# Half of a gate three slots later: moving VectorE and ScalarE work in a hybrid attention layer

## The chip, the core and the metric

The kernel runs on one core of a Trainium2 chip. The metric is the device time of one launch in microseconds (us): the median of the runs shown. TensorE multiplies matrices into PSUM, ScalarE and VectorE work element by element on PSUM and SBUF, GpSimd on SBUF. Each engine has its own queue of instructions, worked off in order, and engines wait for each other through semaphores. DMA transfers are issued from the queues of SyncE and ScalarE.

## What is computed

One layer on x (2048 tokens x 2048 features, float32), cut to what matters:

```
h = rmsnorm(x, ln_gain)
q_a,k_a,v_a,g_a, b_c,c_c,x_c,g_c, q_m,g_m = split(h @ w_in)   # 5376 columns
o_a = swa_sink_attention(q_a, k_a, v_a, ...)   # 16 heads, bands of 128 keys, 64-token chunks
o_c = short_gated_conv(b_c, c_c, x_c, conv_w)
o_m = memory_cross_attention(q_m, mem_h, ...)  # 4 heads, 256 memory tokens
mixed = concat([silu(g_a)*o_a, silu(g_c)*o_c, silu(g_m)*o_m])
out = x + mixed @ w_out
```

The piece that the change touches is `silu(g_m) * o_m`, the memory gate (GM).

## The kernel before

All dense products are float32 in three passes: each operand is split into a high part, which TensorE takes directly, and a low part (the difference), and a product is hi x hi + lo x hi + hi x lo. The tokens go in 4 groups of 512. In a group, the columns of `w_in` are worked off in blocks: KV, QM, QA0, QA1, C, X, B, GM, GC (the conv gate), then two attention gate blocks, then 4 output blocks of `w_out`. A block has 8 *slots* (KV has 4). A slot is 256 rows of weights and 24 dense matmuls of 512 columns (lines 1146 to 1148). Slots 52 to 59 are GM, 60 to 67 are GC.

For each slot, SyncE loads the weights into `raw` (4 buffers), ScalarE copies them in two halves to `w_hi` (line 501, `high`), and GpSimd subtracts for `w_lo` (line 431, `low`). `w_hi` and `w_lo` hold two slots: while TensorE works at slot s, the weights of s + 2 go into the buffers that slot s leaves.

Between the slots lies attention in 24 *units* a group (8 of memory, 16 of banded attention). A unit runs through a chain on several engines:

- scores S (TensorE, line 1237, into `ps_s` and `ps_z`), at the end of the unit's slot; they wait until the unit before has done its exponentials (`exped`);
- softmax: bias, maximum, shift (VectorE, from line 921), exponentials (ScalarE, line 614), normalising and a transpose into `blocks_t` (VectorE, lines 948 and 957);
- four DMAs from `blocks_t` to `probs_t` (SyncE, line 340);
- `pt_hi` (ScalarE, line 622) and `pt_lo` (VectorE, line 889), two slots after the scores;
- values V (TensorE, lines 1265 and 1266), three slots after the scores; then ScalarE and VectorE take the sum out (lines 638 and 901, `attention_out`, `attention_sum`).

Units 19 to 23 have their scores in slots 57, 59, 61, 63 and 64, and their values in 60, 62, 64, 66 and 67. All this is an order written out by hand: tables name the slot of each step, and within a slot each engine has a fixed order of steps. VectorE's is: evacuate the block that ends, `attention_sum`, `probs_low`, `softmax` and `turn_probs`. ScalarE's is: evacuate (the tanh), `high`, the gate's copies, `attention_out`, `probs_high`, `softmax_exp`.

A gate has four parts of 128x512, each on one PSUM bank: ScalarE writes tanh(sum/2) to `stage` (line 590); VectorE makes (tanh + 1) x sum of it and so frees the bank (line 1003); VectorE multiplies with 0.5 and the attention's output (line 1010, the *mixing*); ScalarE copies the result to `mix_hi` (line 596); VectorE subtracts for `mix_lo` (line 1016). `mix_hi` and `mix_lo` are what the output product multiplies. `stage` is used by each gate in turn: a gate's tanh waits for the low parts of the gate before.

Of the kernel before, what the change touches and what calls it, by code (L numbers as in the profile page):

```python
# [52 lines left out]
          "GM": G_M, "GC": G_C}  # L53
GATED = {"GM": (0, 3), "GC": (1, 2)}
LAST_GATES = 2
FLOW_SLOTS = KV_SLOTS + SB_SLOTS * (len(BLOCKS) - 1)
GATE_SLOT0 = FLOW_SLOTS
OUT_SLOT0 = GATE_SLOT0 + LAST_GATES * SB_SLOTS
GROUP_SLOTS = OUT_SLOT0 + 4 * SB_SLOTS
# [31 lines left out]
LAST_SLOT = {}  # L91
# [30 lines left out]
def program(nc, x, mem, ln_gain, w_in, q_norm_a, k_norm_a, sinks, conv_w, mem_ln_gain, w_mem_kv,  # L122
# [4 lines left out]
    with ctx:  # L127
# [357 lines left out]
        def _(act):  # L485
# [107 lines left out]
            def gate_high(g, m, quarter):  # L593
                for b in range(4):
                    act.wait_ge(mixed, g * 16 + m * 4 + b + 1)
                    nc.scalar.activation(mix_hi[:, 4 * quarter + b, :], stage[:, b, :],
                                         ACT.Copy).then_inc(mix_hi_ready, 1)
# [81 lines left out]
            with act.Fori(0, GROUPS) as g:  # L679
                base = g * GROUP_SLOTS + MEM_SLOTS  # L680
                for s in range(FLOW_SLOTS):
                    if s in LAST_SLOT:
                        evacuate(*LAST_SLOT[s], g, base + s + 1)
                    high((s + 2) % 4, base + s + 2)
                    if s in LAST_SLOT and LAST_SLOT[s][1] in GATED:
                        gate_high(g, *GATED[LAST_SLOT[s][1]])
                    if s in VALUES_AT:
                        attention_out(g, VALUES_AT[s])
                    if s in SPLIT_AT:
                        probs_high(g, SPLIT_AT[s])  # L690
                    if s in SCORES_AT:
                        softmax_exp(g, SCORES_AT[s])
                with act.Fori(0, LAST_GATES) as n:
                    for s in range(SB_SLOTS):
                        if s == SB_SLOTS - 1:
                            gate_tanh(g, n + 2, base + GATE_SLOT0 + n * SB_SLOTS + SB_SLOTS)
                        high((s + 2) % 4, base + GATE_SLOT0 + n * SB_SLOTS + s + 2)
                        if s == SB_SLOTS - 1:
                            gate_high(g, n + 2, n)
                with act.Fori(0, 4) as n:  # L700
                    for s in range(SB_SLOTS):
                        tile = g * TT + n + 2 + TT
                        if s == X_LOAD_S:

                            x_load(g * TT + n, x[bass.ds(((g + 1) % GROUPS) * TOK + n * P, P), :])
                        if s == RESID_S:

                            act.wait_ge(mix_lo_ready, g * 16 + 17)
                            act.wait_ge(out_stored, g * 256 + n * 64 + 1)
                            for t in range(TT):  # L710
                                act.dma_start(stage[:, t, :],
                                              x[bass.ds(g * TOK + t * P, P), bass.ds(n * 512, 512)]
                                              ).then_inc(resid_in, 16)
                        high((s + 2) % 4, base + OUT_SLOT0 + n * SB_SLOTS + s + 2)
                        if s == X_SQ_S:
                            act.wait_ge(x_in, (g * TT + n) * 16 + 16)
                            x_square(tile, xt[:, :].rearrange("p (k c) -> p k c", c=P))
                        if s in X_HIGH_AT:
                            for q in X_HIGH_AT[s]:
                                x_high(tile, q, n)  # L720
                        if s == SB_SLOTS - 1:
                            for t in range(TT):
                                act.wait_ge(bank_free[t], g * USES + n + MEM_USES + len(BLOCKS) + LAST_GATES + 1)
                                act.dma_start(out[bass.ds(g * TOK + t * P, P), bass.ds(n * 512, 512)],
                                              stage[:, t, :]).then_inc(out_stored, 16)
# [4 lines left out]
        def _(dve):  # L730
# [266 lines left out]
            def gate(g, m, quarter, units):  # L997


                for b in range(4):  # L1000
                    dve.wait_ge(tanh_ready, g * 16 + m * 4 + b + 1)

                    nc.vector.scalar_tensor_tensor(  # L1003
                        out=stage[:, b, :], in0=stage[:, b, :], scalar=1.0, in1=acc[b][:, :],
                        op0=ALU.add, op1=ALU.mult).then_inc(bank_free[b], 1)
                if units:
                    dve.wait_ge(o_ready, g * UNITS + units + 1)
                for b in range(4):
                    dve.wait_ge(bank_free[b], g * USES + m + MEM_USES + len(BLOCKS) - 1)
                    nc.vector.scalar_tensor_tensor(  # L1010
                        out=stage[:, b, :], in0=stage[:, b, :], scalar=0.5,
                        in1=ungated[:, 4 * quarter + b, :], op0=ALU.mult, op1=ALU.mult
                        ).then_inc(mixed, 1)
                for b in range(4):
                    dve.wait_ge(mix_hi_ready, g * 16 + m * 4 + b + 1)
                    nc.vector.tensor_tensor(mix_lo[:, 4 * quarter + b, :], stage[:, b, :],
                                            mix_hi[:, 4 * quarter + b, :].bitcast(F32),
                                            ALU.subtract).then_inc(mix_lo_ready, 1)
# [64 lines left out]
            with dve.Fori(0, GROUPS) as g:  # L1083
                base = g * GROUP_SLOTS + MEM_SLOTS
                for s in range(FLOW_SLOTS):
                    if s in LAST_SLOT:
                        evacuate(*LAST_SLOT[s], g, base + s + 1)
                    if s == KV_SLOTS:
                        def kv_raw():
                            dve.wait_ge(v_hi, g * 4 + 4)  # L1090
                        key_means(stage[:, 2, :], stage[:, 3, :], A_HEAD, g + 2, kv_raw)
                        key_scale(stage[:, 2, :], 8, A_HEAD, g + 2)
                    if s == K_TURN_SLOT:
                        keys_in(g)
                    if s in VALUES_AT and VALUES_AT[s] >= 8:
                        attention_sum(g, VALUES_AT[s])
                    if s in SPLIT_AT:
                        probs_low(g, SPLIT_AT[s])
                    if s in SCORES_AT:
                        softmax(g, SCORES_AT[s])  # L1100
                        turn_probs(g, SCORES_AT[s])
                    if s in SCALE_AT:
                        scale_queries(g, SCALE_AT[s])
                    if s in Q_TURN_AT:
                        turn_queries(g, *Q_TURN_AT[s])
                    if s in MEAN_AT:
                        if MEAN_AT[s] == 0:
                            memory_query_squares(g)
                        query_means(g, MEAN_AT[s])
                    if s in CONV_AT:  # L1110
                        if CONV_AT[s] == 0:
                            for b in range(4):
                                dve.wait_ge(bank_free[b], g * USES + MEM_USES + 6)
                        conv_block(g, CONV_AT[s])
                        if CONV_AT[s] == 3:
                            conv_edges(g)

                nc.vector.memset(prev_mask[:, :], 0.0).then_inc(unmasked, 1)
                with dve.Fori(0, LAST_GATES) as n:
                    gate(g, n + 2, n, UNITS)  # L1120
                with dve.Fori(0, 4) as n:
                    tile = g * TT + n + 2 + TT
                    x_norm(tile, xt[:, :])
                    x_flip(tile)
                    for q in range(4):
                        x_low(tile, q, n)
                    for t in range(TT):
                        dve.wait_ge(resid_in, g * 256 + n * 64 + 64)
                        sums_stand(dve, g * DONE + n * 3 + MEM_DONE + 3 * (len(BLOCKS) + LAST_GATES),
                                   t, base + OUT_SLOT0 + n * SB_SLOTS + SB_SLOTS)  # L1130
                        nc.vector.tensor_tensor(stage[:, t, :], acc[t][:, :], stage[:, t, :],
                                                ALU.add).then_inc(bank_free[t], 1)
# [226 lines left out]
```

## Time and profile before

| | |
|---|---|
| median of 3 runs | 2799.42 us (2799.24 to 2800.96) |
| profiled execution, first to last instruction (span) | 2796.1 us |
| TensorE matmul busy | 2744.4 us, 98% of the span |
| VectorE | 1357.8 us, 49% |
| ScalarE | 1100.4 us, 39% |
| GpSimd | 1420.2 us, 51% |

The span leaves out what a run needs before its first and after its last instruction: the median is 3.3 us above it. The matmuls overlap each other, so 98% busy does not mean 2% idle to the microsecond; where TensorE stands still is read from its waits and from the starts of its matmuls. The other engines idle about half of the time, which by itself costs nothing.

### The profile page before, as it was taken

Reading aid. Unit: us, or ns where it says so; the run is one execution under the profiler, and the core shown is the slowest. Engines: PE = TensorE matmul, PEld = TensorE weight load, DVE = VectorE, ACT = ScalarE, POOL = GpSimd, SP = SyncE. Lnnn points to the kernel's source line nnn. Section 1 sums busy time; section 2 is a strip of 40 time slices with the busy share of each in tenths; the row PEclk is TensorE's granted clock in tenths of the full one; section 3 lists DMA queues with packets and bytes.
Section 4 is the critical chain, followed back from the end, with each engine's and each line's share of the span. In section 5 each row is a group of like instructions: output and inputs, shape, how many; then the busy total and the mean of one; then the engine's idle time right before and its main releaser. Section 6 shows DMA issues by size and latency. Waiting matters only on the chain.

```text
span 2796.1 us, 39537 instructions
## 1 busy us (share of the span) xinstructions
PE 2744.4 (98%) x12859; PEld 2269.3 (81%) x12859; DVE 1357.8 (49%) x2419; ACT 1100.4 (39%) x2607; POOL 1420.2 (51%) x1034
## 2 busy tenths in 40 slices
PE   6999999999999999999999999999999999999999
PEld 4888887888888888788888888788888888878887
DVE  4345575333525556614534457632534455753335
ACT  6333434434423343524432343443433334344333
POOL 5555544444455554454445555444444555445444
PEclk9999999999999999999999999999999999999999
DMA  6323333345533333334443333233453233333354
GB/s 215 118 88 105 114 102 95 106 135 169 166 96 99 105 118 98 102 98 158 159 151 98 106 98 113 85 120 112 156 182 115 87 103 113 102 98 109 128 175 140
DMA packets 215854, 338.17 MB, mean 121 GB/s; under 512 B 17702, under 2 KB 77172, under 8 KB 212852
## 3 DMA queue, kind: packets, MB, share of 16 engines
q1 hardware_dynamic: 194644, 283.49, 32.8%
q10 hardware_dynamic: 21024, 52.44, 5.6%
q8 instruction: 88, 1.44, 0.2%
q14 instruction: 98, 0.80, 0.1%
HBM read 293.13 MB, written 17.56 MB: 111 GB/s over the span
## 4 chain that ended last, share of the span: by engine, by line
issue 55%; POOL 41%; POOLq 1%; SPq 1%; DMA 1%; PE 1%; ACT 0%; DVE 0%; ACTq 0%
POOL w_lo L431 38%; POOL q_scale L438 2%; POOLq L430 1%; POOL early L446 1%; DMA raw<-in_w_mem_kv 1%; SPq L357 1%; POOL x_scale L438 0%; PE acc L1148 0%; PE acc L1146 0%; PE acc L1147 0%; ACT ps_z L516 0%; SPq L359 0%; POOLq L477 0%; ACT w_hi L501 0%; PE ps_t L1213 0%
## 5 line engine op out<-in xcount | busy, mean ns | idle before, releaser
L431 POOL TENSOR_TENSOR w_lo<-raw,w_hi 128x512 fp32r<-128x512 f32 x964 | 1313.0, 1373 | 1327.2 <-ACT w_hi L501 1324.8
L501 ACT ACTIVATE w_hi<-raw 128x512 fp32r<-128x512 f32 x964 | 592.3, 628 | 1250.9 <-PE acc L1148 1228.6
L1146 PE MATMUL acc<-h_hi,w_hi 128*128 128x512 f32 x1792 | 705.5, 394 | 0.0
L1148 PE MATMUL acc<-h_hi,w_lo 128*128 128x512 f32 x1792 | 698.9, 390 | 0.0
L1147 PE MATMUL acc<-h_lo,w_hi 128*128 128x512 f32 x1792 | 698.8, 390 | 0.0
L1146 PE MATMUL acc<-w_hi,mix_hi 128*128 128x512 f32 x1088 | 425.8, 391 | 4.0 <-POOL w_lo L431 4.0
L1147 PE MATMUL acc<-w_lo,mix_hi 128*128 128x512 f32 x1088 | 424.2, 390 | 0.0
L1148 PE MATMUL acc<-w_hi,mix_lo 128*128 128x512 f32 x1088 | 424.1, 390 | 0.0
L1146 PEld LDWEIGHTS acc<-h_hi,w_hi 128*128 128x128 f32 x1792 | 337.1, 188 | 76.0
L1148 PEld LDWEIGHTS acc<-h_hi,w_lo 128*128 128x128 f32 x1792 | 337.0, 188 | 70.8
L1147 PEld LDWEIGHTS acc<-h_lo,w_hi 128*128 128x128 f32 x1792 | 337.2, 188 | 68.5
L1146 PE MATMUL acc<-w_hi,h_hi 128*128 128x512 f32 (+1 forms) x1024 | 379.9, 371 | 0.2 <-issue 0.2
L1148 PE MATMUL acc<-w_hi,h_lo 128*128 128x512 f32 (+1 forms) x1024 | 372.1, 363 | 0.0
L1147 PE MATMUL acc<-w_lo,h_hi 128*128 128x512 f32 (+1 forms) x1024 | 371.4, 363 | 0.0
L1146 PEld LDWEIGHTS acc<-w_hi,mix_hi 128*128 128x128 f32 x1088 | 204.8, 188 | 47.7 <-issue 3.4
L1148 PEld LDWEIGHTS acc<-w_hi,mix_lo 128*128 128x128 f32 x1088 | 204.8, 188 | 42.6
L1147 PEld LDWEIGHTS acc<-w_lo,mix_hi 128*128 128x128 f32 x1088 | 204.9, 188 | 42.3
L1148 PEld LDWEIGHTS acc<-w_hi,h_lo 128*128 128x128 f32 x1024 | 193.3, 189 | 31.1
L1146 PEld LDWEIGHTS acc<-w_hi,h_hi 128*128 128x128 f32 x1024 | 193.4, 189 | 30.5 <-issue 1.2
L1147 PEld LDWEIGHTS acc<-w_lo,h_hi 128*128 128x128 f32 x1024 | 193.5, 189 | 29.5
L775 DVE STREAM_TRANSPOSE flipped<-xt 32x512 f32<-32x512 f32 x256 | 179.9, 703 | 3.8
L1003 DVE SCALAR_TENSOR_TENSOR stage<-stage,acc 128x512 f32<-128x512 f32 x64 | 43.8, 688 | 275.6 <-ACT stage L590 275.4
(150 smaller groups left out, 2264.0 us busy)
## 6 DMA issues: line engine op xcount, KB each, us to landing
raw<-in_w_in SPq DMA_DIRECT2D x336, 512.0 KB, 3.7
raw<-in_w_out SPq DMA_DIRECT2D x130, 512.0 KB, 3.6
probs_t<-blocks_t SPq DMA_DIRECT2D x384, 64.0 KB, 2.1
xt<-in_x ACTq DMA_DIRECT2D x16, 1024.0 KB, 7.6
stage<-in_x ACTq DMA_DIRECT2D x64, 256.0 KB, 4.4
out<-stage ACTq DMA_DIRECT2D x64, 256.0 KB, 3.5
raw<-in_w_mem_kv SPq DMA_DIRECT2D x16, 512.0 KB, 8.2
ungated<-in_x SPq DMA_DIRECT2D x2, 1024.0 KB, 13.8
```

The lines of the kernel that those rows point to most:

```text
L357: sp.dma_start(first_rows(2 + tile), x[P * tile:P * tile + P, :].rearrange("p (k c) -> p k c", c=P)).then_inc(first_in[2 + tile], 16)
L430: pool.wait_ge(hi_ready, 2 * count + half + 1)
L431: nc.gpsimd.tensor_tensor(w_lo[:, at, :], raw[:, slot_mod, HALF * half:HALF * half + HALF], w_hi[:, at, :].bitcast(F32), ALU.subtract).the ...
L438: nc.gpsimd.tensor_tensor(dst, src, minus_half[:, 0:n], ALU.pow).then_inc(done, 1)
L446: nc.gpsimd.tensor_tensor(early[:, b:b + 2, :], q, q, ALU.mult).then_inc(q_squared, 1)
L501: nc.scalar.activation(w_hi[:, 2 * (slot_mod % 2) + half, :], raw[:, slot_mod, HALF * half:HALF * half + HALF], ACT.Copy).then_inc(hi_read ...
L775: last = nc.vector.transpose(flipped[32 * j:32 * j + 32, :, 32 * i:32 * i + 32], rows[32 * i:32 * i + 32, :, 32 * j:32 * j + 32])
L1003: nc.vector.scalar_tensor_tensor(out=stage[:, b, :], in0=stage[:, b, :], scalar=1.0, in1=acc[b][:, :], op0=ALU.add, op1=ALU.mult).then_inc ...
L1146: nc.tensor.matmul(dst, st[0], mv[0], start=first, stop=False)
L1147: nc.tensor.matmul(dst, st[0], mv[1], start=False, stop=False)
L1148: return nc.tensor.matmul(dst, st[1], mv[0], start=False, stop=last)
```

## The change

The gate of GM is cut in two. Its tanh and its (tanh + 1) x sum stay where they were, in slot 59. Its four mixings and four low parts on VectorE and its four copies to `mix_hi` on ScalarE stand at the end of slot 62, behind the attention work of that slot. The gates of the other blocks are as before.

```diff
+MIX_MEM_AT = 62
@@ ScalarE, slots of a group
-                    if s in LAST_SLOT and LAST_SLOT[s][1] in GATED:
-                        gate_high(g, *GATED[LAST_SLOT[s][1]])
+                    if s in LAST_SLOT and LAST_SLOT[s][1] == "GC":
+                        gate_high(g, *GATED["GC"])
                     if s in VALUES_AT:
                         attention_out(g, VALUES_AT[s])
                     if s in SPLIT_AT:
                         probs_high(g, SPLIT_AT[s])
                     if s in SCORES_AT:
                         softmax_exp(g, SCORES_AT[s])
+                    if s == MIX_MEM_AT:
+                        gate_high(g, *GATED["GM"])
@@ VectorE, def gate(g, m, quarter, units)
                         op0=ALU.add, op1=ALU.mult).then_inc(bank_free[b], 1)
+                if isinstance(m, int) and m == 0:
+                    return
+                gate_mix(g, m, quarter, units)
+
+            def gate_mix(g, m, quarter, units):
+
                 if units:
                     dve.wait_ge(o_ready, g * UNITS + units + 1)
                 for b in range(4):
@@ VectorE, slots of a group
                         if CONV_AT[s] == 3:
                             conv_edges(g)
+                    if s == MIX_MEM_AT:
+                        gate_mix(g, *GATED["GM"], 8)
```

The lines below are VectorE's queue from slot 59 on, before the change: the gate's two steps on `stage`, the low parts, then `pt_lo` of unit 19 and the softmax of unit 20 (which ends in `blocks_t`), `attention_sum` of unit 19, and the same for the next unit.

```order
L1003 SCALAR_TENSOR_TENSOR stage<-stage,acc 128x512 x4
L1009 REGISTER_ALU
L1010 SCALAR_TENSOR_TENSOR stage<-stage,ungated 128x512 x4
L1016 TENSOR_TENSOR mix_lo<-stage,mix_hi 128x512 x4
L889 TENSOR_TENSOR pt_lo<-probs_t,pt_hi 128x512
L921 TENSOR_TENSOR probs<-ps_s,bias 128x256
```

And the same place after it, where line numbers of these functions are 3 to 9 higher:

```order
L1006 SCALAR_TENSOR_TENSOR stage<-stage,acc 128x512 x4
L892 TENSOR_TENSOR pt_lo<-probs_t,pt_hi 128x512
L924 TENSOR_TENSOR probs<-ps_s,bias 128x256
L924 TENSOR_TENSOR probs<-ps_z,bias 128x256
L936 TENSOR_REDUCE neg_max<-probs 128x4
```

`pt_lo` of unit 19 and the softmax of unit 20 now stand right behind the four (tanh + 1) x sum. The eight moved instructions stand two units on, in slot 62, behind the transpose of unit 21 and `attention_sum` of unit 20, and in front of `pt_lo` of unit 21:

```order
L960 STREAM_TRANSPOSE blocks_t<-probs 128x512
L904 TENSOR_TENSOR ungated<-ps_o,ungated 64x4x64 x2
L1018 REGISTER_ALU
L1019 SCALAR_TENSOR_TENSOR stage<-stage,ungated 128x512 x4
L1025 TENSOR_TENSOR mix_lo<-stage,mix_hi 128x512 x4
L892 TENSOR_TENSOR pt_lo<-probs_t,pt_hi 128x512
L924 TENSOR_TENSOR probs<-ps_s,bias 128x256
```

On ScalarE, slot 62 after the change: the copies of slot 64's weights, `attention_out` of unit 20, the four moved copies to `mix_hi`, and then, in slot 63, the copies of slot 65's weights and `pt_hi` of unit 21.

```order
L502 ACTIVATE w_hi<-raw 128x512
L501 REGISTER_ALU
L502 ACTIVATE w_hi<-raw 128x512
L628 REGISTER_ALU
L639 ACTIVATE ungated<-ps_o 64x4x64 x2
L597 ACTIVATE mix_hi<-stage 128x512 x4
L501 ISA
L502 ACTIVATE w_hi<-raw 128x512
L501 REGISTER_ALU
L502 ACTIVATE w_hi<-raw 128x512
L623 ACTIVATE pt_hi<-probs_t 128x512
```

Before, the `mix_hi` copies stood in slot 59, between the copies of slot 61's weights and `pt_hi` of unit 19. The queues of TensorE, GpSimd and SyncE hold the same instructions in the same order as before.

## Rows read from the trace of the kernel before

**Rows 1.** TensorE over the span: stretch, length, busy (count), clock, DMA share, GB/s.

```profile
0.00:2796.10 2796.10, 2744.41 (x12859) 1.00 0.39 121
```

**Rows 2.** Waits of TensorE: us in total, times, longest.

```profile
PE ps_o L1265 <- DVE pt_lo L889: 10.9, 4, 2.7
...
PE ps_s L1229 <- DVE early L882: 6.4, 4, 1.6
...
PE ps_s L1237 <- ACT probs L614: 1.9, 2, 1.0
```

**Rows 3.** Timeline of TensorE, group 0: start, us, instruction, [idle before, releaser].

```profile
450.33 0.37 PE L1237 MATMUL ps_s<-keys,early 64*128 64x128 f32 x1
...
459.45 0.50 PE L1265 MATMUL ps_o<-pt_hi,vals 128*128 128x512 f32 x1 [2.74 <-DVE pt_lo L889]
...
467.21 0.37 PE L1237 MATMUL ps_s<-keys,early 64*128 64x128 f32 x1
...
479.42 0.37 PE L1237 MATMUL ps_s<-keys,early 64*128 64x128 f32 x1
...
485.64 0.39 PE L1265 MATMUL ps_o<-pt_hi,vals 128*128 128x512 f32 x1
...
486.18 0.37 PE L1237 MATMUL ps_s<-keys,early 64*128 64x128 f32 x1
```

**Rows 4.** The same, first matmuls of S20 and S23 in groups 1, 2, 3.

```profile
1125.63 0.37 PE L1237 MATMUL ps_s<-keys,early 64*128 64x128 f32 x1
...
1160.91 0.37 PE L1237 MATMUL ps_s<-keys,early 64*128 64x128 f32 x1 [0.98 <-ACT probs L614]
...
1800.48 0.37 PE L1237 MATMUL ps_s<-keys,early 64*128 64x128 f32 x1
...
1835.72 0.37 PE L1237 MATMUL ps_s<-keys,early 64*128 64x128 f32 x1 [0.94 <-ACT probs L614]
...
2475.48 0.37 PE L1237 MATMUL ps_s<-keys,early 64*128 64x128 f32 x1
...
2511.25 0.37 PE L1237 MATMUL ps_s<-keys,early 64*128 64x128 f32 x1
```

**Rows 5.** Stretches of TensorE behind three waits; the figure after the brackets is the clock.

```profile
459.40:463.50 4.10, 4.05 (x12) 0.63 0.00 0
1134.70:1139.00 4.30, 4.25 (x19) 1.00 0.00 0
186.20:190.00 3.80, 3.80 (x17) 1.00 0.02 4
```

**Rows 6.** Timeline of VectorE, group 0 and (last row) group 1.

```profile
451.67 4.71 DVE L1010 SCALAR_TENSOR_TENSOR stage<-stage,ungated 128x512 f32<-128x512 f32 x4
...
458.72 0.68 DVE L889 TENSOR_TENSOR pt_lo<-probs_t,pt_hi 128x512 fp32r<-128x512 f32 x1
459.32 0.41 DVE L921 TENSOR_TENSOR probs<-ps_s,bias 128x256 f32<-128x256 f32 x1
...
465.18 0.80 DVE L901 TENSOR_TENSOR ungated<-ps_o,ungated 64x256 f32<-64x256 f32 x2
...
470.63 0.42 DVE L921 TENSOR_TENSOR probs<-ps_s,bias 128x256 f32<-128x256 f32 x1
...
1157.22 0.42 DVE L921 TENSOR_TENSOR probs<-ps_s,bias 128x256 f32<-128x256 f32 x1
```

**Rows 7.** Timeline of ScalarE, group 0.

```profile
450.93 1.15 ACT L501 ACTIVATE w_hi<-raw 128x512 fp32r<-128x512 f32 x2
...
469.36 0.63 ACT L622 ACTIVATE pt_hi<-probs_t 128x512 fp32r<-128x512 f32 x1 [1.41 <-DMA probs_t<-blocks_t]
```

**Rows 8.** Timeline of GpSimd, group 0, slot 59.

```profile
451.63 3.00 POOL L431 TENSOR_TENSOR w_lo<-raw,w_hi 128x512 fp32r<-128x512 f32 x2 [3.75 <-ACT w_hi L501]
```

**Rows 9.** Timeline of VectorE and GpSimd at a later gate of group 0.

```profile
554.98 2.38 DVE L1016 TENSOR_TENSOR mix_lo<-stage,mix_hi 128x512 f32 x2
...
555.21 3.28 POOL L431 TENSOR_TENSOR w_lo<-raw,w_hi 128x512 fp32r<-128x512 f32 x2 [3.12 <-ACT w_hi L501]
```

## The prediction

> I write S20, V19 and so on for the score and value matmuls of attention unit 20, 19, and "slot" for one step of 24 dense matmuls.
>
> **What bounds the kernel now.** I read TensorE's busy time over the span first: 2744.4 of 2796.1 us [rows 1], so a change pays only where TensorE stands still or runs slowly. Next the waits by engine, for TensorE alone [rows 2]. After the start-up three of them recur: V19, the first value matmul of slot 60, waits for pt_lo 4 times, once in each token group, 2.7 us each; the memory scores wait 1.6 us 4 times; and a score matmul waits twice for the softmax's exponentials, 1.0 us at most. The first and the last lie beside the memory gate.
>
> Then the timeline of TensorE around that place [rows 3, 4]. In group 0, S21 to S22 is an undisturbed pair: 479.42 - 467.21 = 12.21 us. S22 to V21 is 6.22, V21 to S23 is 0.54, so S22 to S23 is 6.76. Undisturbed, S20 to S23 would be 12.21 + 12.21 + 6.76 = 31.18 us. It is 35.85, 35.28, 35.24 and 35.77 in the four groups: 4.67, 4.10, 4.06 and 4.59 too long, together 17.42 us. That sum is all that there is to win here, and it has three parts. V19 was due 6.22 after S20, at 456.55, and starts at 459.45: 2.90 in each group, 11.6 in all (the wait shown as 2.74 and its ramp). In group 0 the matmuls behind it then run partly at the lower of the clock's two levels: granted clock 0.63 on the mean of 459.4 to 463.5, where 1.00 is 2.4 GHz, after 2.90 us without a start; group 1 stays at 1.00 after the same wait [rows 5]. S20 to S21 is 16.88 in group 0: 16.88 - 12.21 - 2.90 = 1.77 for the clock. The total of group 3 is of the same kind (4.59 without a wait at S23, which has no bracket there), so 1.7 again. Groups 1 and 2 have instead the waits at S23 of 0.98 and 0.94 [rows 4], about 1.2 us each with ramps: 11.6 + 1.8 + 1.7 + 2 x 1.2 = 17.5, the total again within rounding.
>
> Why V19 is late: VectorE does the gate of the memory block as one piece (rows from 451.67 on), the four mixings in 4.71 us and the four low parts behind them, and only at 458.72 pt_lo of unit 19 [rows 6]. pt_hi of unit 19 on ScalarE stands behind the four mix_hi copies as well.
>
> **What the change takes away.** The gate's sums on PSUM stay in slot 59, so the accumulator banks come free as before and the next block's first matmuls wait for nothing new. pt_hi(19) now follows the two weight copies at 450.93 + 1.15 = 452.08 [rows 7], 0.6 long, so pt_lo(19) can start at 452.7. It takes 0.68 undisturbed [rows 6] and up to 1.4 when a GpSimd subtraction (two from 451.63 on, [rows 8]) is under way. It ends by 454.1 at the worst; V19 is due at 456.55. That wait goes entirely, 2.4 us to spare, and with it the clock's fall in groups 0 and 3.
>
> **What it adds, and what is late next.** No instruction is added; eight of VectorE's and four of ScalarE's are moved, no DMA and nothing on GpSimd or SyncE. The moved piece now stands in front of pt_lo(21) and softmax(22), and S23 cannot start until the exponentials of unit 22 are done. I follow that chain, in group 0's times:
> - Softmax(20) starts behind pt_lo(19): 453.3 to 454.0. I take 453.4, with VectorE getting its turn between GpSimd's two subtractions.
> - From there to softmax(21) it is 470.63 - 459.32 = 11.31 us [rows 6], all chain: softmax, transpose, four DMA moves, pt_hi when they land (469.36, released by the DMA [rows 7]), pt_lo. A GpSimd subtraction that pt_lo(20) would now meet adds about 0.4: 465.1.
> - From softmax(21) to the end of attention_sum(20) it is 465.18 + 0.80 - 459.32 = 6.66 [rows 6]: the mixings start at 471.8.
> - Eight instructions at a spacing of 0.60 (458.72 to 459.32 is one such step), were there no GpSimd: 4.8. But the last of these come with GpSimd's next two weight subtractions, since ScalarE, behind its fourth mix_hi, copies the next weights at once. The trace has this very pattern at the later gates [rows 9]: from the start of the third low part (554.98) the third and fourth take 2.38 us instead of 1.28, and GpSimd's pair ends at 555.21 + 3.28 = 558.49, 3.51 after that start. pt_lo(21) is queued while the second subtraction runs, so it goes behind it, +0.5 to softmax(22). So: mixings from 471.8, 0.15 for the tail of an earlier subtraction, six steps of 0.60 to the third low part (475.5), 3.51 + 0.5: softmax(22) at 479.55.
> - From softmax(22) to S23 it is 1160.91 - 1157.22 = 3.69, where S23 waited for it [rows 4, 6]: 483.25.
> S23 is due at 450.33 + 31.18 = 481.51. So TensorE waits there for about 1.7 us in every group: 7.0 in all.
>
> The row shows a low part of 0.68 stretched to some 1.75 beside GpSimd. The Trainium skill (SBUF — State Buffer, "Who interferes with whom") says that a VectorE instruction with both inputs in SBUF and a GpSimd instruction that reads SBUF exclude each other for their whole length, and that the order of issue decides. By that rule mixings, low parts and pt_lo take turns with the subtractions, as above (S23 at 483.25); if the engines did not meet, 3 us of the chain would go and S23 would not wait. The rows at the later gates agree with the rule.
>
> Bounds on the other waits. pt_lo(21) ends at 479.6, V21 is due at 480.99: 1.4 us to spare. ScalarE's mix_hi copies now wait for the mixings in slot 62; behind them stand the weight copies of slot 65, pt_hi(21) and the exponentials. GpSimd ends those weights at 479.0, slot 65 begins 0.64 behind S23, at 483.9: 4.9 to spare. The gate's buffer is wanted next at slot 67, over 20 us later. The bounds of the chain's one unseen item, the moved piece with pt_lo against GpSimd: 3 us less if they do not meet (S23 on time), 2.3 more if two further subtractions fall into it (four mixings took 4.71 where undisturbed they take 4 x 0.60).
>
> **The sum.** Span 2796.1 - 17.42 + 7.0 = 2785.7; the runs lie 3.3 us above the span (median 2799.42): 2789.0.
>
> **The rivals.**
> 1. pt_lo(21) slips in before GpSimd's second subtraction, or the engines hardly meet. For it: it is a matter of some tenths of a us who issues first. Against: the weight copies stand before pt_hi(21) on ScalarE, so GpSimd has its work first. S23 then waits 0 to 0.5 per group: gain 15.4 to 17.4, 2782 to 2784. Chance 0.14.
> 2. The new wait also brings the lower clock. For it: two of the four waits of 2.74 did. Against: the granted clock stays at 1.00 behind the first of the four waits of 1.6, and the other three are like it [rows 5]. At 1.7 each, two groups give 2792.4, four 2795.9. Chance 0.13.
> 3. No change: two further subtractions fall into the moved piece. S23 is 4.0 late per group, 16 in all: gain 1.4, 2798. Chance 0.09.
> 4. Slower: the moved piece and pt_lo meet GpSimd at every step. Eight instructions at 1.78 in place of 0.60 are 9.4 more, of which 2.4 are in my chain: S23 is 8.7 late, 35 in all, 17.5 more than is won: 2817. It decides from 2.6 us on beyond my chain (17.42 / 4 - 1.74), and from 1.4 on V21 is late too. For it: two of four mixings met GpSimd in slot 59. Against: GpSimd has two subtractions of 1.3 a slot, and in slot 62 their weights are copied before the mixings start. Chance 0.06.
>
> **How the numbers follow.** The forecast has 0.58, with a range of its own of 2787 to 2791.5. Faster by over 0.2% (5.6 us, about what a measurement of this kernel can tell) means under 2793.8: the forecast, rival 1 and the milder half of rival 2, 0.80. Within 0.2%: the rest of rival 2 and rival 3, 0.14; slower 0.06. The range takes in rivals 1 and 2 and leaves out 3 and 4: 2782.5 to 2796.
>
> **What would show it.** Right: no wait at V19; four waits of 1.2 to 2.2 us at S23, released by the exponentials; granted clock 1.00 behind V19; S20 to S23 of about 32.9 us in all groups; a low part or pt_lo(21) of over 1.5 us beside GpSimd's pair in slot 63. Wrong: S23 without a wait (rival 1), a clock under 1 behind S23 (rival 2), a wait at V21, or S20 to S23 over 35.5.

## The result and the profile after

The changed kernel takes 2784.07 us (2783.58 to 2787.57, 5 runs) against 2799.42 before; ratio 0.9948, interval 0.9936 to 0.996. The forecast was 2789.0 us, with a range of 2782.5 to 2796. The profiled execution has a span of 2783.7 us and took 2785.54.

The first row below is TensorE over the span, the others are its waits (us in total, times, longest); they answer to [rows 1] and [rows 2]:

```profile
0.00:2783.70 2783.70, 2741.54 (x12859) 1.00 0.39 121
```

```profile
PE ps_s L1240 <- DVE early L885: 6.4, 4, 1.6
...
PE ps_s L1248 <- ACT probs L615: 3.5, 4, 1.9
```

The wait of V19 for pt_lo is gone, the memory scores' is as it was, and the third row has doubled its count: S23 now waits in every group. The timeline of TensorE answers to [rows 3, 4]. It shows the first matmuls of S20, V19, S23 and V22 of group 0, then S23 of groups 1, 2 and 3, and last V22 of group 3:

```profile
450.08 0.37 PE L1248 MATMUL ps_s<-keys,early 64*128 64x128 f32 x1
...
456.30 0.39 PE L1276 MATMUL ps_o<-pt_hi,vals 128*128 128x512 f32 x1
...
481.87 0.37 PE L1248 MATMUL ps_s<-keys,early 64*128 64x128 f32 x1 [0.54 <-ACT probs L615]
...
493.53 0.39 PE L1276 MATMUL ps_o<-pt_hi,vals 128*128 128x512 f32 x1
...
1153.08 0.37 PE L1248 MATMUL ps_s<-keys,early 64*128 64x128 f32 x1 [0.53 <-ACT probs L615]
...
1824.40 0.37 PE L1248 MATMUL ps_s<-keys,early 64*128 64x128 f32 x1 [0.52 <-ACT probs L615]
...
2497.45 0.37 PE L1248 MATMUL ps_s<-keys,early 64*128 64x128 f32 x1 [1.89 <-ACT probs L615]
...
2510.65 0.39 PE L1276 MATMUL ps_o<-pt_hi,vals 128*128 128x512 f32 x1
```

V19 comes 6.22 us behind S20, as undisturbed. S20 to S23 is 31.79, 31.78, 31.77 and 33.14 in the four groups: 0.61, 0.60, 0.59 and 1.96 over 31.18, together 3.76 where it was 17.42. Stretches of TensorE behind V19 in group 0 and behind S23 in group 3, as in [rows 5]:

```profile
456.20:460.00 3.80, 3.80 (x19) 1.00 0.01 2
2497.50:2501.60 4.10, 4.10 (x17) 0.58 0.08 18
```

Behind S23 of group 3 the clock falls. From S23 to V22, the next value matmul, it is 13.20 us there and 11.66 in group 0, so the lower clock costs 1.54 us. So 17.42 - 3.76 - 1.54 = 12.1 us of the 12.4 by which the spans differ come from the stretch that was predicted.

How the one group differs from the three shows on VectorE, as in [rows 6]. The rows are of group 0 and then of group 3, from the low parts to `shift`, the last step of unit 22's softmax that is shown:

```profile
474.33 2.48 DVE L1025 TENSOR_TENSOR mix_lo<-stage,mix_hi 128x512 fp32r<-128x512 f32 x4
476.74 0.68 DVE L892 TENSOR_TENSOR pt_lo<-probs_t,pt_hi 128x512 fp32r<-128x512 f32 x1
477.34 0.41 DVE L924 TENSOR_TENSOR probs<-ps_s,bias 128x256 f32<-128x256 f32 x1
...
478.83 1.00 DVE L939 TENSOR_TENSOR shift<-neg_max,neg_sink 128x4 f32<-128x4 f32 x1
...
2488.55 3.58 DVE L1025 TENSOR_TENSOR mix_lo<-stage,mix_hi 128x512 fp32r<-128x512 f32 x4
2492.06 1.78 DVE L892 TENSOR_TENSOR pt_lo<-probs_t,pt_hi 128x512 fp32r<-128x512 f32 x1
2493.76 0.41 DVE L924 TENSOR_TENSOR probs<-ps_s,bias 128x256 f32<-128x256 f32 x1
...
2495.26 0.16 DVE L939 TENSOR_TENSOR shift<-neg_max,neg_sink 128x4 f32<-128x4 f32 x1
```

Beside them run GpSimd's subtractions for slot 65. The rows show the first and the second of group 0 and the first of group 3:

```profile
475.67 2.90 POOL L432 TENSOR_TENSOR w_lo<-raw,w_hi 128x512 fp32r<-128x512 f32 x1 [3.62 <-ACT w_hi L502]
...
478.53 1.29 POOL L432 TENSOR_TENSOR w_lo<-raw,w_hi 128x512 fp32r<-128x512 f32 x1
...
2489.89 1.69 POOL L432 TENSOR_TENSOR w_lo<-raw,w_hi 128x512 fp32r<-128x512 f32 x1 [3.62 <-ACT w_hi L502]
```

In group 0 VectorE keeps its pace through the fourth low part and pt_lo(21), and GpSimd's first subtraction is drawn out to 2.90 us; its second then falls on the small `shift` of unit 22, which takes 1.00 instead of 0.16. Groups 1 and 2 are the same; I call this the first kind. In group 3 GpSimd comes in after the third low part, and the fourth and pt_lo(21) take 1.78 each. That is the pattern of [rows 9], which the prediction had put into all four groups; I call it the second kind.

### The profile page after: what moved, and what is told of

Same layout as the page of the kernel before. It is cut to its first block, busy times and chain, and to the rows that moved or that the text cites. A ratio compares the mean times of both kernels' runs of the same rounds, so it can differ in the third digit from the quotient of the medians.

```text
span 2783.7 us, 39537 instructions
## 1 busy us (share of the span) xinstructions
PE 2741.5 (98%) x12859; PEld 2268.6 (81%) x12859; DVE 1358.6 (49%) x2419; ACT 1098.9 (39%) x2607; POOL 1425.9 (51%) x1034
## 3 DMA queue, kind: packets, MB, share of 16 engines
q1 hardware_dynamic: 194644, 283.49, 32.9%
## 4 chain that ended last, share of the span: by engine, by line
issue 54%; POOL 41%; POOLq 1%; SPq 1%; DMA 1%; PE 1%; ACT 0%; DVE 0%; ACTq 0%
POOL w_lo L432 38%; POOL q_scale L439 2%; POOLq L431 1%; POOL early L447 1%; DMA raw<-in_w_mem_kv 1%; SPq L358 1%; POOL x_scale L439 0%; PE acc L1159 0%; PE acc L1157 0%; PE acc L1158 0%; ACT ps_z L517 0%; SPq L360 0%; POOLq L478 0%; ACT w_hi L502 0%; PE ps_t L1224 0%
```

## The experiments

Three theories stand against each other. Theory 1: what is left at S23 is set by the softmax chain; the moved piece, with what it and its neighbours lose to GpSimd, overruns the gap it stands in. Theory 2: ScalarE's queue sets it (the mix_hi copies before slot 65's weights and pt_hi(21)). Theory 3: the gain is V19's wait, and the new place does not matter.

**The piece in two halves**, mixings at the end of slot 60, copies and low parts at the end of slot 62:

```diff
-                    if s == MIX_MEM_AT:
+                    if s == MIX_MEM_AT - 2:
                         gate_mix(g, *GATED["GM"], 8)      # now the mixings alone
+                    if s == MIX_MEM_AT:
+                        gate_low(g, *GATED["GM"])         # the four low parts
```

> The changed kernel with the four mixings of the memory gate at the end of slot 60 (VectorE has nothing to do there for 4 us, between attention_sum of unit 19 and pt_lo of unit 20) and only the mix_hi copies and the low parts at the end of slot 62. Theory 1 (chain and port): S23 waits in the changed kernel because VectorE's moved piece, with the time that it and its neighbours lose to GpSimd's subtractions of slot 65, ends after the chain of softmax has no slack left. Halved, each part fits into a gap: no wait at S23 in any group, S20 to S23 of 31.2 us, 2781.5 to 2783 us, runs closer together than those of the changed kernel. Theory 2 (ScalarE's queue): S23 waits because the mix_hi copies stand in front of the weight copies of slot 65 and pt_hi of unit 21; they still do: S23 waits 0.5 or more in every group, 2784 us.

Measured: 2780.67 us (2780.49 to 2781.28), ratio 0.9938 (0.9924 to 0.9951), S20 to S23 31.28 in all groups: S23 is 0.1 late, too little to be listed as a wait. The time is 0.8 under the range that was expected. VectorE:

```profile
459.55 3.96 DVE L1019 SCALAR_TENSOR_TENSOR stage<-stage,ungated 128x512 f32<-128x512 f32 x4
463.57 1.64 DVE L892 TENSOR_TENSOR pt_lo<-probs_t,pt_hi 128x512 fp32r<-128x512 f32 x1
...
471.83 5.04 DVE L1030 TENSOR_TENSOR mix_lo<-stage,mix_hi 128x512 fp32r<-128x512 f32 x4
476.79 0.68 DVE L892 TENSOR_TENSOR pt_lo<-probs_t,pt_hi 128x512 fp32r<-128x512 f32 x1
477.39 0.41 DVE L924 TENSOR_TENSOR probs<-ps_s,bias 128x256 f32<-128x256 f32 x1
...
478.89 0.16 DVE L939 TENSOR_TENSOR shift<-neg_max,neg_sink 128x4 f32<-128x4 f32 x1
```

GpSimd's two subtractions for slot 65:

```profile
473.30 1.32 POOL L432 TENSOR_TENSOR w_lo<-raw,w_hi 128x512 fp32r<-128x512 f32 x1 [0.98 <-ACT w_hi L502]
475.02 1.29 POOL L432 TENSOR_TENSOR w_lo<-raw,w_hi 128x512 fp32r<-128x512 f32 x1 [0.41 <-ACT w_hi L502]
```

The mixings fit between attention_sum(19) and pt_lo(20), where VectorE waited for DMAs. The low parts take 5.04 us, twice their undisturbed time. So it is not that VectorE is done earlier: counted from S20 (449.80 here, 450.08 in the changed kernel), softmax(22) starts at 27.59, where it was 27.26 in groups of the first kind and 29.45 in the second. What is gone is GpSimd on `shift`, which takes 0.16 again: the mix_hi copies no longer wait for the mixings, slot 65's weights are copied earlier (first copy at 472.60 here, 474.98 in the changed kernel), and GpSimd is done with them at 476.3. The order of ScalarE's steps is unchanged, but their times are not, so this run doesn't decide between theory 1 and theory 2; the run with zeros, below, does.

**pt_hi and pt_lo of unit 19 ahead, the piece left in slot 59:**

```diff
+                    if s == MIX_MEM_AT:                   # 59, ahead of softmax of unit 20
+                        gate_mix(g, *GATED["GM"], 8)      # ScalarE: gate_high, likewise
                     if s in SCORES_AT:
                         softmax(g, SCORES_AT[s])
```

> The whole gate stays in slot 59; only pt_hi and pt_lo of unit 19 go ahead of the mixings and the mix_hi copies; softmax of unit 20 stays behind the gate. Theory 1: V19 doesn't wait, but the chain of softmax is as late as before the change: S21 waits about 1.6 us, S23 about 3.6, together 5.2 per group against 4.36 before the change: 2798 to 2804 us. Theory 3 (the gain is V19's wait and its clock, wherever the piece stands): 2784 to 2787 us.

Measured: 2797.7 us (2795.85 to 2800.63), ratio 0.9998 (0.9989 to 1.0007): no gain. V19 is on time, and S20 to S23 is 35.27, 35.26, 35.24 and 35.27, as long as in the groups of before without the lower clock (35.28 and 35.24). TensorE's waits of that kernel (4 of the 7 for w_lo, 6.2 us together, stand here, the rest in the start-up):

```profile
PE acc L1157 <- POOL w_lo L432: 9.9, 7, 2.7
PE ps_s L1248 <- ACT probs L615: 6.1, 8, 1.9
```

S21 waits 0.40, then slot 62 waits 1.56 for its weights, whose copies stand behind the exponentials of unit 20 on ScalarE, then S23 0.3 to 1.9; behind the 1.56 the clock falls in two groups. S23 comes 4.1 late in each group, where 5.2 was expected, and the time is 0.3 under the expected range; the weights' wait had been missed. Softmax(22) starts 31.55 to 31.58 after S20, against 31.54 to 31.66 before: the chain is as late as it was, and it alone sets S23, whatever TensorE waits for on the way. Theory 3 falls.

**GpSimd reads no SBUF for slot 65:** it writes zeros for these low parts; the low products of that slot are left out.

```diff
+                    if zero:                              # slot 65 alone
+                        nc.gpsimd.tensor_tensor(tiny[:, half:half + 1], minus_half[:, 0:1],
+                                                minus_half[:, 0:1], ALU.mult)
+                        nc.gpsimd.memset(w_lo[:, at, :].bitcast(F32), 0.0).then_inc(lo_ready, 1)
+                        continue
```

> The changed kernel, but GpSimd writes zeros for the low parts of slot 65's weights, so reads nothing from SBUF there (these low products are left out, all else runs). Theory 1: pt_lo of unit 21 and the shift of unit 22 take 0.68 and 0.16 us in all four groups, S23 comes without a wait: 2781.5 to 2783 us. Theory 2: the copies on ScalarE stand as they do, S23 waits 0.5 or more in all groups: 2784 us.

Measured: 2780.51 us (2779.32 to 2781.86), ratio 0.9937 (0.9922 to 0.9953), S20 to S23 31.18 in all groups, the undisturbed length; the time is 1.0 under the range that was expected. VectorE, GpSimd and, in the last row, slot 65's copies on ScalarE:

```profile
476.75 0.68 DVE L898 TENSOR_TENSOR pt_lo<-probs_t,pt_hi 128x512 fp32r<-128x512 f32 x1
...
478.85 0.16 DVE L945 TENSOR_TENSOR shift<-neg_max,neg_sink 128x4 f32<-128x4 f32 x1
```

```profile
475.68 1.80 POOL L434 TENSOR_TENSOR tiny<-minus_half 128x1 f32<-128x1 f32 x1 [3.62 <-ACT w_hi L508]
477.42 0.52 POOL L436 MEMSET w_lo<- 128x512 f32 x1
```

```profile
474.99 1.14 ACT L508 ACTIVATE w_hi<-raw 128x512 fp32r<-128x512 f32 x2
```

ScalarE's copies run at the times of the changed kernel (474.99 and 474.98), and the wait is gone: theory 2 falls. Pt_lo(21) starts as in groups of the first kind (476.75 and 476.74), and the one step that differs up to S23 is `shift`; there it was GpSimd's second subtraction. Even a one-column GpSimd instruction with SBUF operands takes 1.80 there (its second, later, 0.19): held up, not slowed by its size.

**Four more subtractions in the same place:**

```diff
+                    for b in range(4):
+                        dve.wait_ge(mix_hi_ready, g * 16 + m * 4 + b + 1)
+                        nc.vector.tensor_tensor(early[:, 8 + b, :], stage[:, b, :],
+                                                mix_hi[:, 4 * quarter + b, :].bitcast(F32),
+                                                ALU.subtract)
```

> The changed kernel with four more subtractions of the low parts' size on VectorE in front of the low parts in slot 62 (results unused): 2.4 us more in that place. Theory 1: no slack is left there, so S23 waits 2.4 us more in each group, 3.0 to 4.4, and the clock falls behind it in some groups (1.5 to 1.8 us each): 2793 to 2801 us. Theory 3: VectorE's time away from slot 59 costs nothing: 2784 us.

Measured: 2800.14 us (2795.16 to 2806.61), ratio 1.0005 (0.9996 to 1.0015): the whole gain lost. S20 to S23 is 34.17, 35.54, 35.55 and 34.16; S23 waits 2.8 to 2.9 in each group, and V21 1.2 in the two middle ones. The clock falls behind three of the four waits (clock of the stretches behind S23, groups 0 to 3):

```profile
484.60:488.40 3.80, 3.80 (x13) 0.60 0.14 32
1161.20:1164.30 3.10, 3.10 (x9) 0.51 0.05 12
1838.50:1843.40 4.90, 4.90 (x14) 0.50 0.24 55
2514.90:2518.60 3.70, 3.70 (x18) 1.00 0.14 31
```

GpSimd's first subtraction for slot 65 in group 0 and in group 1:

```profile
475.36 5.32 POOL L432 TENSOR_TENSOR w_lo<-raw,w_hi 128x512 fp32r<-128x512 f32 x1 [3.62 <-ACT w_hi L502]
...
1150.60 1.70 POOL L432 TENSOR_TENSOR w_lo<-raw,w_hi 128x512 fp32r<-128x512 f32 x1 [3.62 <-ACT w_hi L502]
```

Groups 0 and 3 are of the first kind, 1 and 2 of the second. Against a group of the same kind in the changed kernel they are 2.38 and 2.40 longer (34.17 - 31.79, 35.54 - 33.14), and 2.4 of VectorE's time was added. So VectorE's time in that place goes to TensorE one for one, as theory 1 has it. The rest of the loss is one more group of the second kind and the lower clock, which costs 1.6, 1.6 and 3.0 us from S23 to V22.

**The piece whole, at the end of slot 59 and of slot 60** (`MIX_MEM_AT = 59`, `= 60`):

> The moved piece whole at the end of slot 59, behind softmax of unit 20. Theory 1: on ScalarE the mix_hi copies now wait for mixings that start at about 459 (the time in group 0), and the weight copies of slot 62 stand behind them; on VectorE the piece ends at about 464.5, so pt_lo of unit 20 and softmax of unit 21 are 0.7 to 1.5 late. TensorE waits at slot 62 for weights, 1 to 2.5 us per group, and no more than 0.5 at S23: 2785 to 2792 us. Theory 3 (any place behind pt_lo of unit 19 gives the same): 2784 us.

> The moved piece whole at the end of slot 60, where VectorE has 4 us with nothing to do while the DMAs of unit 20 land. Theory 1: mixings from 459.8 or 460.3 on, low parts until 465, meeting GpSimd's subtractions of slot 63, so softmax of unit 21 starts 0.8 to 1.9 late; unit 22 then comes without anything in its way, S23 waits 0 to 0.45 in each group: 2780.5 to 2783.5 us, between the split kernel and the changed one. Theory 3: 2784 us.

Measured: slot 59 2791.82 us (2790.32 to 2793.47), ratio 0.9973 (0.9963 to 0.9983), a wait of 2.04 for slot 62's weights in each group, the lower clock behind one of the four, and no wait at S23; slot 60 2782.07 us (2781.13 to 2783.32), ratio 0.9939 (0.9924 to 0.9954), S23 waits 0.16 and 0.17 in two groups and 0.13 and 0.14 in the others. Both as theory 1 said. On the same chip slot 60 is 2.1 us under slot 62 (2784.16 below), with ranges that overlap; S20 to S23 is 31.38 to 31.43 there.

**The changed and the split kernel once more, on one chip:**

> The changed kernel once more, beside the split one on the same chip. If two groups of the first profile differ only by which of VectorE and GpSimd went first (three groups with S23 waiting 0.5, one with 1.9 and a slower clock behind it), another execution may show another count of such groups; each costs 1.36 us, and 1.7 more where the clock falls: 2782.5 to 2788 us, 2 to 4 over the split kernel.

> The split kernel once more, on the same chip as the changed one. Theory 1: no wait at S23, spread under 1.5 us, 2 to 4 us under the changed kernel. Theory 2: no difference from it that can be told.

Measured: changed 2784.16 us (2782.82 to 2785.03), split 2781.82 us (2781.45 to 2782.81); the ranges just fail to overlap. S20 to S23 is 31.30 to 31.33 in the split kernel. In this profile of the changed kernel all four groups are of the first kind: S23 waits 0.53 four times, S20 to S23 is 31.77 or 31.78 in each, and the span is 2781.0, 2.7 under the first profile's. That is the price of one group of the second kind, 1.36 and 1.5 for the clock, to within 0.2.

**GpSimd's pair 0.1 us later:**

```diff
                         gate_high(g, *GATED["GM"])
+                        nc.scalar.activation(tiny[:, :], minus_half[:, 0:1], ACT.Copy)
```

> The changed kernel with one ScalarE copy of 128x1 in front of the weight copies of slot 65, so that GpSimd's first subtraction of slot 65 is issued about 0.1 us later: about 0.25 instead of 0.14 us after the third low part's start. Theory 4 (that moment decides who goes first; at the later gates, issued 0.24 after, GpSimd went next every time): the fourth low part and pt_lo of unit 21 take 1.78 in all groups, S23 waits 1.9 in each (0.5 before), 1.36 us more per group, and the clock falls behind it in some groups (1.7 each): 2788 to 2796 us. Theory 5 (chance, whatever the moment): a mixture as in the changed kernel, 2783 to 2786 us.

Measured: 2787.03 us (2785.41 to 2789.9), ratio 0.9955 (0.9938 to 0.9972), 3 us over the changed kernel's medians for a copy of 0.2 us, though the ranges overlap, and 1.0 under the range of theory 4. S20 to S23 is 32.04, 32.05, 33.13 and 32.04. The third low part, GpSimd's first subtraction and pt_lo of group 0:

```profile
475.34 0.68 DVE L1027 TENSOR_TENSOR mix_lo<-stage,mix_hi 128x512 fp32r<-128x512 f32 x1
...
476.56 1.75 DVE L894 TENSOR_TENSOR pt_lo<-probs_t,pt_hi 128x512 fp32r<-128x512 f32 x1
```

```profile
475.56 2.20 POOL L433 TENSOR_TENSOR w_lo<-raw,w_hi 128x512 fp32r<-128x512 f32 x1 [3.71 <-ACT w_hi L503]
```

Issued 0.22 after the third low part's start, GpSimd now lets one more VectorE instruction pass (2.20), not two more (2.90), in groups 0, 1 and 3. Group 2 shows the full pattern of [rows 9]. So pt_lo(21) meets GpSimd in all four groups, where it did in one of the changed kernel's eight. Theory 4 is half right: a tenth of a microsecond changes the order, but not as simply as expected. The 2.20 stands in none of those eight groups, so it is not the same mixture, and theory 5 falls.

**All kernels together.** Where S23 waits for the exponentials, however briefly, it starts 3.69 us (the prediction's step) after softmax(22) does, plus what `shift` takes beyond its 0.16, to within 0.02 us. That holds in every such group, in nine of the eleven profiles, with softmax(22) anywhere from 27.24 to 31.86 after S20. So what delays S23 in these kernels is what delays softmax(22), and the time lost on `shift`.

## Why the prediction was right, and where it was not

- *V19's wait goes entirely, with it the clock's fall behind it.* Right: pt_lo(19) starts at 452.38 (forecast 452.7), takes 0.85, and V19 is on time in all groups, at clock 1.00. The 1.4 that the prediction allowed pt_lo beside GpSimd was too little as a worst case, since [rows 9] give near 1.8 for such an instruction; with 2.4 us to spare it made no difference.
- *The next to be late is S23, by the softmax chain.* Right in place and releaser in all four groups, and the runs that change that chain (split, zeros, doubled) move S23 with it.
- *S23 waits about 1.7 us in every group, 7.0 in all.* This term was mis-sized: S23 is 3.76 late in all in the first profile and 2.4 in the second. The step that failed is "pt_lo(21) is queued while the second subtraction runs, so it goes behind it", with the stretched low parts before it. Softmax(21) was forecast for 465.1 and the mixings for 471.8 (measured 464.87 and 471.54, with S20 itself 0.25 earlier), so the chain held up to there. From the third low part to softmax(22) the forecast has 3.51 + 0.5 = 4.01. In the one group of the second kind it took 4.00. In the seven of the first kind, three of four and then four of four, it took 1.81: VectorE did not let GpSimd in until pt_lo(21) was done. That is rival 1, given 0.14, save that the second subtraction met `shift`, which took 0.84 more, and 0.6 of it reached S23. The rival's wait of 0 to 0.5 was near the 0.53.
- *The time.* That it lies in the stated range is owed to rival 1, which the range took in: 2784.07 is outside the forecast's own 2787 to 2791.5. Of the prediction's signs of being right, those at V19 came in full; the waits of 1.2 to 2.2, the 32.9 from S20 to S23 and the stretched low part came in one group of four.
- *Rival 2, the lower clock behind the new wait*, given 0.13, came in one group of the first profile: 1.5 us, where 1.7 had been worked out.
- *The base.* The sum added 3.3 us to the span. The runs of the changed kernel lie 1.77 to 1.84 above their spans, so by estimate the profiled execution of before took about 2797.9, 1.5 under its median.

The sum again, for the profiled execution: 2789.0 - 3.2 (S23) + 1.5 (clock) - 1.5 (base) - 0.3 (elsewhere) = 2785.5; it took 2785.54. The rule that the prediction names from the Trainium skill (SBUF — State Buffer, "Who interferes with whom") says that the two exclude each other for their whole length. These rows agree: in group 0 `shift` ends at 479.83, and GpSimd's second subtraction at 479.82. The Trainium skill's other half, that the order of issue decides, does not agree, as far as the profile dates the starts: GpSimd's first subtraction, started before the fourth low part and pt_lo(21), was passed by both.

## What to carry to other kernels

Taking away the longest wait won nothing while the work that caused it stayed in the same chain (the run with pt_hi and pt_lo ahead: 0.9998). The work has to go into a gap of that chain, and it is the gap's length beside the piece's, with what both lose to a neighbour engine, that gives the gain. Moving a piece also moves what stands behind it on other engines: the split kernel gains because GpSimd's subtractions come before the softmax and no longer on it. It is 2.3 us under the changed kernel on the same chip and 17 under the one before; the whole piece in slot 60 (2782.07) can't be told from it. Where two engines exclude each other, a sum needs both orders: a shift of 0.1 us mostly set which came, and at the same offset both were seen.

## What was not expected of the hardware

VectorE instructions with two SBUF operands in a row can keep GpSimd out until the last of them is done. Issued about 0.14 us after the start of one, its subtraction took 2.90 us instead of 1.29 in 7 of 8 groups of the changed kernel, and 5.32 in two groups of the kernel with four more subtractions, with six more passing it. But in the other group and in the other two GpSimd went next at the same offset. Over all profiles kept here, it was passed by all that were queued there in 21 of 24 cases at 0.13 to 0.15 us, and went next in 41 of 44 at 0.24 to 0.25 us, at the later gates. What sets the two apart in the engines stays open.

The lower clock (0.50 in the rows of that kernel) came behind waits of 1.56 (pt_hi and pt_lo ahead, two of four), 1.89 (the one), 2.04 (slot 59, one of four), 2.74 before the change (two of four) and 2.8 to 2.9 us (three of four). It stayed away behind three of 1.86 to 1.88 and behind all of the memory scores' 1.6. The length of the wait alone does not tell, and what else does was not tried.
